# Weight tiles between the sample products of RWKV, and identity products moved, in a two-layer hybrid decoder step

## What was changed

Two tiles are run inside the readout for each of the four pairs of heads, after samples 1 and 5, eight in each layer, under a new step `sy_in` of the plan. The tiles of the stream stay the same; the steps behind the readout begin eight tiles further in it. Five identity products are put between attention two and the transpose behind it, in each layer. At the beginning the last call of `keep_warm` makes 10 products and not 14. `keep_warm` writes columns 384 to 511 of its bank and no longer columns 0 to 127.

```diff
-    rw_last = [('sa', 16), ('sv', 7), ('sy', 17), ('gn', 5), ('gnss', 8), ('gnsp', 9)]
+    rw_last = [('sa', 16), ('sv', 7), ('sy', 17), ('sy_in', 8), ('gn', 5), ('gnss', 8), ('gnsp', 9)]
...
+            def keep_warm(n):
+
+                for _ in range(n):
+                    mm(ps[:, 7, 384:512], ident, ident, start=True, stop=True)
+
...
+                def one(self, name):
+
+                    if self.i < self.plan[name]:
+                        next(self.stream)
+                        self.i += 1
+
...
-            def keep_warm(n):
-
-                for _ in range(n):
-                    mm(ps[:, 7, 0:128], ident, ident, start=True, stop=True)
...
-            keep_warm(14)
+            keep_warm(10)
...
                             i = 8 * p + b
                             last = mm(ps[r, 5 + 2 * e, i:i + 1], srw[r, p, b, :], px[r, p, SEQ + b:SEQ + b + 1],
                                       start=True, stop=True)
+                        if b % 4 == 1:
+                            bg.one('sy_in')
                 last.then_inc(S.rw_sample_y, 1)
...
                 attention(l, True, 2 * l + 1, bg)
+                keep_warm(5)
                 tr(ps[0:AP_ * NS + AP_, 7, 0:128], mnf[:, :], ident).then_inc(S.state_turned, 1)
```

## The computation

```python
def step(s, inp):                       # RWKV-7, per position; for a sample there is one
    r_t, lw_t, k_t, v_t, kk_t, a_t = inp
    sa = jnp.einsum('bhk,bhkv->bhv', kk_t, s)
    s = (jnp.exp(lw_t)[..., None] * s
         - (kk_t * a_t)[..., None] * sa[..., None, :]
         + k_t[..., None] * v_t[..., None, :])
    return s, jnp.einsum('bhk,bhkv->bhv', r_t, s)
...
mix = jnp.concatenate([o_rw, o_ret, o_ml], -1).astype(x.dtype) @ lp['w_out']
x1 = _layernorm(ALPHA * x + mix, lp['ln1_g'], lp['ln1_b'])
hdn = jax.nn.silu(x1 @ lp['w_gate']) * (x1 @ lp['w_up'])
x2 = _layernorm(ALPHA * x1 + hdn @ lp['w_down'], lp['ln2_g'], lp['ln2_b'])
```

## The kernel as it stood

| | before |
|---|---|
| median of 3 runs | 2737.56 us (2736.91 to 2741.97) |
| profiled execution | 2740.7 us, its span 2738.7 us |
| mean granted clock of TensorE | 0.992 |
| TensorE busy | 2682.1 us, 98% |
| VectorE busy | 1625.0 us, 59% |
| ScalarE busy | 1163.5 us, 42% |
| chain that ended last | TensorE 88%, VectorE 7%, ScalarE 2%, issue 2% |

### Its profile

The page is one execution under the profiler, slowest core; times in us unless marked ns, Lnnn a source line. Parts: engine busy times, 40 slices in busy tenths (PEclk is TensorE's granted clock), DMA queues, the critical chain, the costliest instruction groups (busy, mean ns, idle before and its releaser), DMA issues.

```text
span 2738.7 us, 55835 instructions
## 1 busy us (share of the span) xinstructions
PE 2682.1 (98%) x23639; PEld 2626.5 (96%) x23639; DVE 1625.0 (59%) x1767; ACT 1163.5 (42%) x1463; POOL 0.2 (0%) x4
## 2 busy tenths in 40 slices
PE   9999999999999999999999999999999999999997
PEld 9998989999999999999998998998999999999997
DVE  6567456787545454454586574577964545455444
ACT  4445334455333333333364453353643333333332
POOL 0000000000000000000000000000000000000000
PEclk9999999999999999999999999999999999999998
DMA  8553235366666666555565542253666666666653
GB/s 252 172 157 102 78 97 173 109 185 188 182 179 181 179 176 185 176 184 180 182 189 167 174 124 75 81 164 113 199 188 181 179 181 176 184 182 182 208 180 114
DMA packets 281317, 448.98 MB, mean 164 GB/s; under 512 B 45334, under 2 KB 76624, under 8 KB 280856
## 3 DMA queue, kind: packets, MB, share of 16 engines
q1 hardware_dynamic: 280058, 444.36, 54.5%
q10 hardware_dynamic: 1088, 2.10, 0.3%
HBM read 433.00 MB, written 11.78 MB: 162 GB/s over the span
## 4 chain that ended last, share of the span: by engine, by line
PE 88%; DVE 7%; ACT 2%; issue 2%; DMA 0%; SPq 0%; DVEq 0%; ACTq 0%
PE psum L722 20%; PE psum L724 19%; PE psum L723 19%; PE psum L755 6%; PE psum L757 5%; PE psum L756 5%; DVE w_lo L1786 2%; ACT w_hi L1359 1%; PE psum L745 1%; PE psum L746 1%; PE psum L747 1%; PE psum L972 1%; PE psum L1133 1%; PE psum L1118 1%; PE psum L1122 1%
## 5 line engine op out<-in xcount | busy, mean ns | idle before, releaser
L1782 DVE TENSOR_TENSOR w_lo<-w_raw,w_hi 128x1024 fp32r<-128x1024 f32 x496 | 606.2, 1225 | 680.5 <-ACT w_hi L1346 679.4
L1346 ACT ACTIVATE w_hi<-w_raw 128x1024 fp32r<-128x1024 f32 x504 | 533.8, 1060 | 886.8 <-PE psum L724 863.1
L722 PE MATMUL psum<-x_hi,w_lo 128*128 128x264 f32 (+3 forms) x3072 | 876.6, 285 | 1.2 <-DVE w_lo L1786 1.0
L723 PE MATMUL psum<-x_lo,w_hi 128*128 128x264 f32 (+3 forms) x3072 | 873.8, 284 | 0.0
L724 PE MATMUL psum<-x_hi,w_hi 128*128 128x264 f32 (+3 forms) x3072 | 873.3, 284 | 0.0
L722 PEld LDWEIGHTS psum<-x_hi,w_lo 128*128 128x128 f32 x3072 | 578.3, 188 | 2.1 <-DVE w_lo L1786 1.2
L723 PEld LDWEIGHTS psum<-x_lo,w_hi 128*128 128x128 f32 x3072 | 579.6, 189 | 0.2
L724 PEld LDWEIGHTS psum<-x_hi,w_hi 128*128 128x128 f32 x3072 | 578.5, 188 | 0.0
L1786 DVE TENSOR_TENSOR w_lo<-w_raw,w_hi 128x1024 fp32r<-128x1024 f32 x304 | 367.7, 1223 | 203.3 <-ACT w_hi L1359 187.0
L755 PE MATMUL psum<-x_hi,w_lo 128*128 128x264 f32 (+1 forms) x1376 | 411.9, 299 | 8.4 <-DVE w_lo L1786 5.0
L1359 ACT ACTIVATE w_hi<-w_raw 128x1024 fp32r<-128x1024 f32 x292 | 304.2, 1054 | 268.5 <-PE psum L757 162.4
(11 more groups left out here) (501 smaller groups left out, 2525.7 us busy)
## 6 DMA issues: line engine op xcount, KB each, us to landing
w_raw<-in_w_in SPq DMA_DIRECT2D x192, 512.0 KB, 4.0
w_raw<-in_w_gate SPq DMA_DIRECT2D x176, 512.0 KB, 3.8
w_raw<-in_w_up SPq DMA_DIRECT2D x176, 512.0 KB, 4.0
w_raw<-in_w_down SPq DMA_DIRECT2D x176, 512.0 KB, 3.8
w_raw<-in_w_out SPq DMA_DIRECT2D x64, 512.0 KB, 4.3
w_raw<-in_w_in SPq DMA_DIRECT2D x16, 262.0 KB, 2.8
r_sample<-in_state_ret SPq DMA_DIRECT2D x6, 512.0 KB, 7.4
out_s_ret<-r_sample SPq DMA_DIRECT2D x6, 512.0 KB, 5.4
```

The costliest lines, as they stand in the source:

```text
L722: mm(out, w1, bh[:, k, 0:nt], start=(k == 0), stop=False)
L723: mm(out, w0, bl[:, k, 0:nt], start=False, stop=False)
L1346: A(wh[:, j, :, :], raw[:, j, :, :], ACT.Copy).then_inc(S.hi_ready, 1)
L1782: TT(wl[:, j, :, :], raw[:, j, :, :], wh[:, j, :, :].bitcast(F32), ALU.subtract).then_inc(S.lo_ready, 1)
```

## On the chip

About level: a run takes 0.32% more time than it did.

The changed kernel took 2748.8 us (median of 8 runs, 2745.5 to 2756.0), the kernel before 2741.3 us beside it. The ratio is 1.0032, with a 95% interval of 1.0023 to 1.0041: slower by about 8 us, where 3 us less was forecast. The forecast of 2734.4 us started from the 2737.6 us of the first three runs; beside the change the kernel before measured 3.7 us more than that, which is a part of the distance to 2748.8 and has nothing to do with the change. The profiled execution took 2746.9 us.

A forecast was written before the change was run, and what follows sets the result against it. TensorE sets the time, 98% busy. 4.5 us of readout clock, minus 3.2 for switches, plus 1.6 behind attention two, plus 0.3 at the beginning, is 3.2 us saved: 2734.4 us from 2737.6, range 2730.0 to 2738.3.

The forecast's parts named there:

- The step that failed: the clock: At the two readouts: tiles between one-column products hold TensorE's clock; 5.6 us of loss, taken as 4.5 us given back.
- its way to the slower side: At the readouts: clock still falls, eight tiles at half speed, switches cost in full; ends near 2740 us; slower 0.05.
- The switches: In each readout: eight round trips between one-column products and tiles at 0.2 us, 1.6 us a layer, 3.2 us lost.
- Moves those tiles and adds none: In the readouts: eight weight tiles between one-column products are only moved, none added; each is a switch and back.
- The five products behind attention two: Behind attention two: about 1.2 us inside a 1.87 us wait, so free; hold layer 0's clock, 1.6 us; layer 1 nothing.
- The beginning: Four fewer identity products let the first weight tile start at most some tenths earlier; counted as 0.3 us saved.

## Afterwards

### Why the prediction was wrong

**The main cause.** The eight tiles inside each sample readout made the kernel slower, and nothing else in the change did. With these tiles alone the kernel took 1.0057 of the time before (15 us more), and the change without them took 0.9993. The loss has two parts. At full clock (span times granted clock) the changed kernel needs 6.0 us more than before, 2723.2 against 2717.2. To the clock it loses 3.3 us more (standard error 1.2), 24.4 against 21.1.

**The step that failed: the clock.** The forecast counted 4.5 us given back at the two readouts, on the view that weight tiles between the one-column products would hold the clock up. Spread singly, they didn't. The clock fell inside both readouts of the changed kernel all the same and stayed at half longer, while tiles, switches and the half clock drew the readout of layer 0 out from 5.0 to 11.6 us. In the profiles the two readouts lost 10.0 us to the clock (0.87 and 0.88 over 40 us) where they had lost 5.6. The sign of this term was wrong. The prediction named this mechanism in one sentence as its way to the slower side, but with an end near 2740 us, which it didn't work out, and only 0.05 for slower; the two readouts alone lost 4.4 us more, 2.8 of them in layer 1.

What cost the clock was that the tiles were spread; their work alone did not. With the same eight tiles in one block inside the readout the executions lost 20.9 us to the clock, and with all of them ahead of the readout 22.2, no more than the 21.1 before beyond the noise; singly, without the rest of the change, they lost 29.7. In four twos the clock held through both readouts in the profiled execution; over all executions the loss was 24.3 us (standard error 2.5), with a mean clock of 0.993 or 0.994 in three of seven and 0.989 or 0.990 in four. Why the single tiles do worst isn't shown.

**The switches: right mechanism, somewhat too small.** A way from one-column products to a tile and back was put at 0.2 us, from one edge of the old readout. The new timeline shows 0.26 us: eight products and a tile take 1.11 us, and 0.85 apart. Sixteen such ways are 4.2 us, not 3.2, by this price most of the 6.0 us at full clock; with the waits of 0.8 us told below, 1.0 us is left that no row explains. Half the switches and half the tiles measured less than the price says in the mean, 0.9 us for eight ways where it gives 2.1 (1.3 against the runs of the kernel before beside it); in the five of twelve executions that kept a clock of 0.993 or more it was 2.0 us (2.4). The Trainium skill (TensorEngine Tiling (Array Packing), Key Properties) says that a change of tiling mode drains TensorE. The trace agrees that each change costs, 0.26 us for the pair; no run here tells the drain from a weight load that a one-column product is too short to cover.

**A cost that the forecast didn't have: VectorE's order.** "Moves those tiles and adds none" held for TensorE alone. The other engines follow the same plan, so with eight tiles, one slab, counted in the readout, VectorE converts three slabs and not two between copying the readout and centring it, 1.2 us more. In the changed kernel this shows as waits of 0.5 and 0.3 us only; TensorE at half clock was late itself. With the eight tiles in four twos, where the clock held in the profiled execution, TensorE waited 2.2 us behind each readout. That fits what two kernels measured: halving the switches at the same count of tiles left 5.8 us at full clock (6.2 against the runs beside it), while four tiles with the same four switches, where VectorE converts two slabs as before, left 0.9 (1.3). A held clock didn't make the tiles free: with eight tiles in four twos the three of seven executions that kept a clock of 0.993 or 0.994 still took 2745.1 to 2746.0 us, where the kernel before took 2740.2 in the median.

**A later readout costs next to nothing by itself.** With the eight tiles just ahead of it and none inside, the kernel took 1.0008 (0.9999 to 1.0017) of the time before.

**The five products behind attention two: right, but seen too narrowly.** They were to lie in a wait and to keep the clock. The wait of 1.87 us became 0.81, and the clock didn't fall there. The forecast gave layer 1 nothing because no fall stood there in the one trace; yet a fall stands there in five of the six profiles without the products, and in five of six in layer 0, and in none of the two profiles with them, in either layer. Each costs about 1.6 us (0.96 over 40 us). The change without the tiles in the readout measured 2 us less than before, with an interval that holds the same time (0.9984 to 1.0002).

**The beginning: nothing, against 0.3 us.** TensorE waits 0.67 us for VectorE's `x_lo`, and the first tile starts 0.08 us earlier than before. The four products had filled a wait.

**The sum by what was measured.** Minus 4.4 for the readouts' clock, minus 4.2 for the switches, minus 0.8 for VectorE's order and plus 1.6 behind attention two make an estimate of 7.8 us slower, beside 7.5 between the medians. That it comes so close is partly luck, since the terms come from one profile of each kernel and the clock fell elsewhere too.

**What stays open.** The change lost 5.3 us less to the clock than the tiles in the readout alone. In the profiles the two falls behind attention two are 3.2 us of that. The rest isn't explained: other falls came and went between profiles, such as one of 3.6 us at 1640 to 1680 us, ahead of the readout of layer 1, which stands in two profiles (before, and the change without the tiles) and not in two others (the change, and the tiles alone).

### What to carry to other kernels

A filler is not free because its work has to be done anyway: count the switches of shape on both its sides, and every engine that follows the same plan. Before counting on a filler to hold the clock, measure it in several arrangements: here single tiles between thin products lost more of the clock than no tiles, and the same tiles in one block or ahead of the thin work lost no more. A filler in a wait is the safer kind, since it costs nothing there (five identity products took 1.1 us off a wait of 1.9), though its gain of 2 us in the whole kernel wasn't clear of the noise. Read falls of the clock from several profiles, not from one.

### What the runs showed of the hardware

- The clock fell with TensorE recorded as busy throughout: 2.00 of 2.00 us, at 0.50. The Trainium skill (TensorE: Matmul & The Clock Gate, HAM oscillation — how this bites in real kernels) tells of falls behind waits for transfers. The trace of these readouts shows another case: no wait stood ahead of the fall, so records without a gap didn't mean that the clock held.
- How the tiles were arranged went with the clock, at the same work: the eight tiles spread singly among the one-column products lost 29.7 us (standard error 1.0) to the clock, in one block 20.9 (1.2).
- The same program keeps or loses its clock from run to run. With four tiles in each readout five of twelve executions took 2738.9 to 2740.5 us at a mean clock of 0.993 or 0.994, and seven took 2744.8 to 2749.1 us at 0.989 to 0.991. One profile shows one of these cases.
